# The low halves of the last query pieces, made on GpSimd behind the gathers instead of on VectorE

## The chip, the cores and the metric

The kernel runs on one core of one Trainium2 chip. The metric is the device time of one execution in microseconds (us), the median over runs. Engines are named as the profile names them: PE (TensorE matmul), PEld (its weight load), DVE (VectorE), ACT (ScalarE), POOL (GpSimd), SP (SyncE, which here only issues DMAs).

## The reference, cut to what matters

One transformer block on 256 tokens of width 2048 in float32: differential attention, sparse attention, cross-attention, and last a feed-forward layer that looks up experts. Only the last part matters here:

```python
q = (xc @ wq).reshape(B, C, PEER_HEADS, PEER_DQ)          # 2048 x 2048 query matrix
s1, s2 = q[..., :half] . keys1,  q[..., half:] . keys2    # 8 heads
v1, i1 = lax.top_k(s1, 16);  v2, i2 = lax.top_k(s2, 16)
sc, ci = lax.top_k(v1 + v2 (all pairs), 16)
e = i1[ci // 16] * 128 + i2[ci % 16]                      # 16 experts of 16384 per token and head
a = gelu(einsum('bchkd,bcd->bchk', U[e], xc))
return einsum('bchk,bchkd->bcd', softmax(sc) * a, V[e])
```

So for each of 256 tokens and 8 heads, 16 rows of U and 16 rows of V, each of 2048 float32 numbers, are read from memory: 65,536 rows of 8 KB.

## The kernel before

**Weights in pieces.** Every matrix product runs in tiles of 512 output columns, a tile in 8 pieces of 256 input rows (a piece is 128 partitions x 1024 numbers, 512 KB). Float32 accuracy comes from a split: SP loads a raw piece into one of 4 slots of `wraw`; ACT copies it, rounded, into the high half of a slot of `ws` (line 1041, counted by `w_hi`); DVE subtracts that from the raw piece into the low half (`lo`, line 1422, counted by `w_split`); PE then does three matmuls for each of the 4 products (lines 626 to 628) and counts the piece in `w_used`. SP loads a slot again once `w_split` shows that its low half was made. The query matrix `peer_wq` is the last of the matrices: four tiles, `T_PQ` to `T_PQ + 3`.

**Units.** The expert layer is cut into 16 units, one for each head and half of the tokens. For a unit, `route` (on DVE) finds the 16 experts of each of 128 tokens and writes their numbers to `idx_u`. POOL then issues 16 gathers, each an indirect DMA of 128 rows of U (1 MB), into the 4 slots of `u_ring`; DVE multiplies each with the tokens and sums (`dot`, line 1826, counted by `dot_done`). So a gather may be issued when the dot four before it is done. The V rows are gathered in the same way into the 4 slots of `v_ring` and added up by PE (line 996).

**The overlap around the change.** The first units start before the queries of the later heads are known. While PE works on tiles `T_PQ + 1` to `T_PQ + 3`, units 0 and 1 run their U gathers and dots. DVE's order there is written out: dot 0, one low half, dot 1, one low half, and so on for 18 low halves (`pieces`); these are the pieces 6 to 23 of the 24 in the three tiles, since a low half is made three pieces (`AHEAD`) before PE needs it. POOL only issues gathers in this time: 16 of unit 0 (line 531), a small copy (line 552), 6 of unit 1 (line 542); then it waits until PE has used the last piece, and from there issues V and U gathers in turn (lines 548 and 542, later 531 and 536 in a loop) until the end.

Of the kernel before, what the change touches and what calls it, by code (L numbers as in the profile page):

```python
# [29 lines left out]
F32 = mybir.dt.float32  # L30
# [3 lines left out]
ALU = mybir.AluOpType  # L34
# [9 lines left out]
PIECES = 8  # L44
KS = KT // PIECES
WR = 4
AHEAD = 3
# [22 lines left out]
PH, PK, NKEYS = 8, 16, 128  # L70
# [6 lines left out]
T_KV, T_QKV, T_NG, T_BG, T_BR, T_WO, T_XQ, T_XO, T_PQ = 0, 2, 13, 14, 22, 26, 30, 31, 32  # L77
# [22 lines left out]
RING = 4  # L100
# [37 lines left out]
def block_program(nc, x, mem, positions, norm_mix_g, w_in, lq1, lk1, lq2, lk2, subln_g, cmp_pos, ck1, ck2,  # L138
# [3 lines left out]
    with ctx:  # L142
        def sb(name, shape, dt=F32):
            return ctx.enter_context(nc.sbuf_tensor(name, shape, dt))

        def sem(name):
            return ctx.enter_context(nc.semaphore(name))
# [6 lines left out]
        def at_kb(name, kb, shape, dt=F32):  # L154
            return nc.alloc_sbuf_tensor_at(name, shape, dt, offset=origin + int(kb * KB))

        wraw = at_kb("wraw", 0, [P, WR, KS, NW])
        gfin = at_kb("gfin", 0, [P, D])
        ws = at_kb("ws", 16, [P, WR, 2, KS, NW], F32R)
# [34 lines left out]
        u_ring = big[:, 0:RING * D].rearrange("p (r d) -> p r d", r=RING)  # L194
# [80 lines left out]
        idx_u = [sb(f"idx_u{i}", [P, PK], U32) for i in range(2)]  # L275
# [24 lines left out]
        w_hi, w_split, w_used = sem("w_hi"), sem("w_split"), sem("w_used")  # L300
# [17 lines left out]
        idx_ready, idx_v_ready = map(sem, ("idx_ready", "idx_v_ready"))  # L318

        pool_turns, pe_turns, dve_turns = map(sem, ("pool_turns", "pe_turns", "dve_turns"))  # L320
        u_landed = [sem(f"u_landed{r}") for r in range(RING)]
        v_landed = [sem(f"v_landed{r}") for r in range(RING)]
        dot_done, v_used, route_scores, route_exp, gelu_done, ga_ready, diag_ready, vacc_free, y_done = map(
            sem, ("dot_done", "v_used", "route_scores", "route_exp", "gelu_done", "ga_ready", "diag_ready", "vacc_free", "y_done"))
# [118 lines left out]
        def _(pool):  # L443
# [70 lines left out]
            def step(par, has_u, has_v, u):  # L514

                if has_v:
                    if not (isinstance(u, int) and u == 1):
                        pool.wait_ge(v_used, u * 16 + (RING - 32))
                        pool.sem_inc(pool_turns, 1)
                    nc.gpsimd.tensor_copy(idx_v[1 - par][:, :], idx_u[1 - par][:, :]).then_inc(idx_v_ready, 1)  # L520
                    pool.wait_ge(idx_v_ready, u)
                    pool.sem_inc(pool_turns, 1)
                if has_u:
                    pool.wait_ge(idx_ready, u + 1)
                    pool.sem_inc(pool_turns, 1)
                for j in range(PK):
                    r = j % RING
                    if has_u:
                        pool.wait_ge(dot_done, u * 16 + (j + 1))
                        pool.sem_inc(pool_turns, 1)  # L530
                        nc.gpsimd.indirect_dma_start(u_ring[:, r, :], None, peer_u[0],  # L531
                                                     bass.IndirectOffsetOnAxis(ap=idx_u[par][:, j:j + 1], axis=0)).then_inc(u_landed[r], 16)
                    if has_v:
                        pool.wait_ge(v_used, u * 16 + (j + 1 - 16))
                        pool.sem_inc(pool_turns, 1)
                        nc.gpsimd.indirect_dma_start(v_ring[:, r, :], None, peer_v[0],  # L536
                                                     bass.IndirectOffsetOnAxis(ap=idx_v[1 - par][:, j:j + 1], axis=0)).then_inc(v_landed[r], 16)

            def gather_u(j):

                pool.wait_ge(dot_done, 16 + j + 1)
                nc.gpsimd.indirect_dma_start(u_ring[:, j % RING, :], None, peer_u[0],
                                             bass.IndirectOffsetOnAxis(ap=idx_u[1][:, j:j + 1], axis=0)).then_inc(u_landed[j % RING], 16)
# [4 lines left out]
                nc.gpsimd.indirect_dma_start(v_ring[:, j % RING, :], None, peer_v[0],  # L548
                                             bass.IndirectOffsetOnAxis(ap=idx_v[0][:, j:j + 1], axis=0)).then_inc(v_landed[j % RING], 16)

            step(0, True, False, 0)
            nc.gpsimd.tensor_copy(idx_v[0][:, :], idx_u[0][:, :]).then_inc(idx_v_ready, 1)
            pool.wait_ge(idx_v_ready, 1)
            pool.wait_ge(idx_ready, 2)
            for j in range(U_LEAD):
                gather_u(j)
            pool.wait_ge(w_used, N_TILES * PIECES + WR)
            for j in range(U_LEAD, PK):
                gather_v(j - U_LEAD)
# [816 lines left out]
        def _(dve):  # L1376
# [41 lines left out]
            def lo(n, tile, cols=NW):  # L1418

                q = n + AHEAD  # L1420
                dve.wait_ge(w_hi, tile * PIECES + (q + 1))
                V.tensor_tensor(ws[:, q % WR, 1, :, 0:cols], wraw[:, q % WR, :, 0:cols], ws[:, q % WR, 0, :, 0:cols].bitcast(F32),  # L1422
                                ALU.subtract).then_inc(w_split, 1)
# [148 lines left out]
            with dve.Fori(0, N_G) as g:  # L1572
                link.loop(g, ATT_STEPS)
                for j in range(2):
                    CS, TC = ((4, 5), (8, 9))[j]
                    step = g * 2 + j
# [68 lines left out]
                    tile = step + T_BG  # L1645
# [171 lines left out]
            def route_weights(u, par):  # L1817
                dve.wait_ge(route_exp, u + 1)
                link(V.reciprocal(exs[:, 1:2], exs[:, 0:1]))
                link(V.tensor_scalar(gw[:, par, :], ex[:, :], exs[:, 1:2], None, ALU.mult))  # L1820

            def dot(u, par, j):
                r = j % RING
                dve.wait_ge(u_landed[r], u * 64 + 16 * (j // RING + 1))
                dve.wait_ge(dot_done, u * 16 + (j + RING))
                V.scalar_tensor_tensor(out=product, in0=u_ring[:, r, :], scalar=1.0, in1=xn3[:, par, :], op0=ALU.mult, op1=ALU.mult,  # L1826
                                       accum_out=dots[:, par, j:j + 1]).then_inc(dot_done, 1)

            def weigh(u, par):
                dve.wait_ge(gelu_done, u + 1)  # L1830
                V.tensor_tensor(ga[:, par, :], act_u[:, :], gw[:, par, :], ALU.mult).then_inc(ga_ready, 1)
# [13 lines left out]
            for n in range(3):  # L1845
                lo(n, T_PQ + 1)

            pieces = [(T_PQ + 1 + n // PIECES, n % PIECES) for n in range(3, 3 * PIECES - AHEAD)]
            for j in range(PK):
                dot(0, 0, j)  # L1850
                tile, n = pieces[j]
                lo(n, tile)

            def step(u, par, add, route_next):
                if add:
# [8 lines left out]

            for j in range(PK):
                dot(1, 1, j)
                for tile, n in pieces[PK + j:PK + j + 1]:
                    lo(n, tile)
                if j == 3:
                    route(2, scores[:, 512:768], 0)  # L1870
                if j == 5:
                    weigh(0, 0)
                    for hh in range(2):
                        dve.wait_ge(tp_free[hh], (G_PQ + 14) // 2 + 2)
                if j == 8:
                    route_weights(2, 0)
# [84 lines left out]
```

## Time and profile before

| | us |
|---|---|
| median of 3 runs | 2302.77 (2301.32 to 2305.63) |
| the profiled execution, its time | 2300.31 |
| its span, from the first to the last instruction | 2298.6 |
| PE busy | 1917.2 (83%) |
| DVE busy | 1379.8 (60%) |
| POOL busy | 699.4 (30%) |
| ACT busy | 624.9 (27%) |
| bytes moved by DMA | 700.74 MB, 305 GB/s over the span |

The profile is one execution. A busy share is an average over stages that have different limits, so the table alone doesn't tell what bounds the stretch of the change, from about 978 to 1047 us of the span.

### The profile page before, as it was taken

How to read it: one execution, taken by the hardware profiler on the slowest of the kernel's cores; microseconds unless marked ns; L12 is line 12 of the kernel's file. 1: busy time of each engine (PE TensorE's matmuls, PEld its weight loads, DVE VectorE, ACT ScalarE, POOL GpSimd, SP SyncE). 2: the span in 40 equal slices, each digit the busy share in tenths (PEclk: the TensorE clock that was granted, in tenths of full speed). 3: DMA queues.
4: the chain of work that ended last, by engine and by line, in shares of the span. 5: the costliest groups of instructions: out<-in, count | busy, mean ns of one | idle time of the engine just before them, and what ended most of it. 6: DMA issues, size and time to landing. Idle time of an engine off the chain costs nothing.

```text
span 2298.6 us, 23464 instructions
## 1 busy us (share of the span) xinstructions
PE 1917.2 (83%) x6767; PEld 1167.0 (51%) x6767; DVE 1379.8 (60%) x2221; ACT 624.9 (27%) x1096; POOL 699.4 (30%) x613
## 2 busy tenths in 40 slices
PE   6999989999999998887877777777777777777777
PEld 5888877777778786774322222322223232233222
DVE  5544546676756555787456656655664665566544
ACT  4544445555544344442111110111011011111101
POOL 1000000000000000135455455455545554555532
PEclk9999999999989999999999999999999999999998
DMA  7566743333335663599999999999999999999997
GB/s 263 171 186 201 221 134 93 109 109 110 109 122 183 225 199 104 174 390 368 407 422 417 422 412 417 422 422 422 421 422 422 422 422 422 422 422 421 422 422 321
DMA packets 159129, 700.74 MB, mean 305 GB/s; under 512 B 15424, under 2 KB 19552, under 8 KB 92400
## 3 DMA queue, kind: packets, MB, share of 16 engines
q0 software_dynamic: 74144, 537.32, 56.5%
q1 hardware_dynamic: 84944, 162.94, 22.8%
q8 instruction: 18, 0.29, 0.1%
q14 instruction: 23, 0.19, 0.0%
HBM read 698.11 MB, written 2.10 MB: 305 GB/s over the span
## 4 chain that ended last, share of the span: by engine, by line
PE 41%; DMA 35%; issue 11%; DVE 9%; ACT 2%; POOL 1%; DVEq 0%; SPq 0%; POOLq 0%; ACTq 0%
DMA v_ring<-in_peer_v_dram,idx_v 18%; DMA big<-in_peer_u_dram,idx_u 13%; PE banks L626 10%; PE banks L628 9%; PE banks L627 9%; PE banks L996 6%; DVE big L1826 2%; PE banks L723 2%; PE banks L742 2%; PE banks L612 1%; DMA wraw<-in_peer_wq_dram 1%; ACT ws L1041 1%; DVE ws L1422 1%; DVE vmem L1781 1%; PE banks L733 1%
## 5 line engine op out<-in xcount | busy, mean ns | idle before, releaser
L996 PE MATMUL banks<-v_ring,kxT 128*128 128x512 f32 x1920 | 895.7, 612 | 293.5 <-DMA v_ring<-in_peer_v_dram,idx_v 246.4
L1826 DVE SCALAR_TENSOR_TENSOR big<-big,xn 128x2048 f32<-128x2048 f32 x256 | 586.8, 2292 | 384.0 <-DMA big<-in_peer_u_dram,idx_u 381.5
L996 PEld LDWEIGHTS banks<-v_ring,kxT 128*128 128x128 f32 x1920 | 352.0, 192 | 836.5 <-issue 586.3
L1422 DVE TENSOR_TENSOR ws<-wraw,ws 128x1024 fp32r<-128x1024 f32 (+1 forms) x288 | 345.0, 1202 | 238.9 <-ACT ws L1041 236.5
L531 POOL DMA_INDIRECT big<-in_peer_u_dram,idx_u x240 | 336.9, 1404 | 292.9 <-PE banks L996 102.8
L1041 ACT ACTIVATE ws<-wraw 128x1024 fp32r<-128x1024 f32 (+1 forms) x288 | 296.8, 1035 | 314.8 <-PE banks L628 232.2
L626 PE MATMUL banks<-ws,xr 128*128 128x512 f32 x864 | 348.6, 404 | 15.8 <-DVE ws L1422 11.6
L536 POOL DMA_INDIRECT v_ring<-in_peer_v_dram,idx_v x224 | 257.4, 1149 | 298.0 <-PE banks L996 253.9
L628 PE MATMUL banks<-ws,xr 128*128 128x512 f32 x864 | 340.1, 394 | 0.0
L627 PE MATMUL banks<-ws,xr 128*128 128x512 f32 x864 | 340.0, 394 | 0.0
L1345 ACT ACTIVATE kxT<-ident,ga 128x128 f32<-128x128 f32 x240 | 88.7, 396 | 650.2 <-PE banks L996 639.3
L626 PEld LDWEIGHTS banks<-ws,xr 128*128 128x128 f32 x864 | 164.6, 190 | 56.8 <-DVE ws L1422 8.7
L628 PEld LDWEIGHTS banks<-ws,xr 128*128 128x128 f32 x864 | 164.2, 190 | 35.4
L627 PEld LDWEIGHTS banks<-ws,xr 128*128 128x128 f32 x864 | 164.7, 191 | 32.0
L477 POOL TENSOR_TENSOR rstd<-msq,nhalf 128x1 f32<-128x1 f32 x9 | 4.9, 557 | 374.5 <-DVE msq L1409 304.4
L508 POOL TENSOR_TENSOR ms<-ms,nhalf 128x2 f32<-128x2 f32 x8 | 5.5, 692 | 273.0 <-DVE ms L1604 273.0
L626 PE MATMUL banks<-ws,orr 128*128 128x512 f32 x192 | 78.1, 407 | 2.8 <-ACT big L1072 2.3
L627 PE MATMUL banks<-ws,orr 128*128 128x512 f32 x192 | 76.7, 400 | 0.0
L628 PE MATMUL banks<-ws,orr 128*128 128x512 f32 x192 | 76.7, 399 | 0.0
L1836 DVE TENSOR_TENSOR h<-banks,h 128x2048 f32<-128x2048 f32 x15 | 34.4, 2291 | 59.1 <-PE banks L996 59.1
L488 POOL COPY att<-big 128x256 f32<-128x256 f32 x8 | 4.8, 644 | 196.8 <-DVEq L1542 196.8
L1292 ACT ACTIVATE ex<-sc,nsc 128x16 f32<-128x16 f32 x16 | 4.9, 307 | 209.6 <-DVE nsc L1798 209.6
(261 smaller groups left out, 1542.2 us busy)
## 6 DMA issues: line engine op xcount, KB each, us to landing
wraw<-in_w_in_dram SPq DMA_DIRECT2D x152, 512.0 KB
wraw<-in_w_out_dram SPq DMA_DIRECT2D x32, 512.0 KB
wraw<-in_peer_wq_dram SPq DMA_DIRECT2D x32, 512.0 KB
wraw<-in_w_xkv_dram SPq DMA_DIRECT2D x16, 512.0 KB
wraw<-in_w_branch_da_dram SPq DMA_DIRECT2D x16, 512.0 KB
wraw<-in_w_branch_nsa_dram SPq DMA_DIRECT2D x16, 512.0 KB
wraw<-in_w_xq_dram SPq DMA_DIRECT2D x8, 512.0 KB
wraw<-in_w_xo_dram SPq DMA_DIRECT2D x8, 512.0 KB
```

The lines of the kernel that those rows point to most:

```text
L531: nc.gpsimd.indirect_dma_start(u_ring[:, r, :], None, peer_u[0], bass.IndirectOffsetOnAxis(ap=idx_u[par][:, j:j + 1], axis=0)).then_inc(u_ ...
L536: nc.gpsimd.indirect_dma_start(v_ring[:, r, :], None, peer_v[0], bass.IndirectOffsetOnAxis(ap=idx_v[1 - par][:, j:j + 1], axis=0)).then_in ...
L626: nc.tensor.matmul(dst, hi, w_h, start=(n == first and k == 0), stop=False)
L627: nc.tensor.matmul(dst, hi, w_l, start=False, stop=False)
L628: last = nc.tensor.matmul(dst, lo, w_h, start=False, stop=(n == final and k == KS - 1))
L723: last = nc.tensor.matmul(B[4 + u % 2][:, m * nk:(m + 1) * nk], q, k, start=True, stop=True)
L742: last = nc.tensor.matmul(dst, a, v, start=(n == 0), stop=(n == len(terms) - 1))
L996: last = nc.tensor.matmul(B[4 + n], diag[:, r, :], v_ring[:, r, n * NW:(n + 1) * NW], start=(j == 0), stop=(j == PK - 1))
L1041: A(ws[:, q % WR, 0, :, 0:cols], wraw[:, q % WR, :, 0:cols], ACT.Copy).then_inc(w_hi, 1)
L1345: A(diag[:, j % RING, :], ident[:, :], ACT.Copy, scale=ga[:, par, j:j + 1]).then_inc(diag_ready, 1)
L1422: V.tensor_tensor(ws[:, q % WR, 1, :, 0:cols], wraw[:, q % WR, :, 0:cols], ws[:, q % WR, 0, :, 0:cols].bitcast(F32), ALU.subtract).then_in ...
L1826: V.scalar_tensor_tensor(out=product, in0=u_ring[:, r, :], scalar=1.0, in1=xn3[:, par, :], op0=ALU.mult, op1=ALU.mult, accum_out=dots[:, p ...
```

## The change

The 18 low halves of `pieces` leave DVE's stream, and POOL makes them. In unit 0, POOL issues gathers 0 to 3, waits until DVE has made the six low halves that stay with it, and from gather 3 on makes one low half behind each gather (13 of them); the other 5 stand behind the first five gathers of unit 1. A gather still waits for its dot, a low half for the high half of its piece (`w_hi`). SP and PE wait on the same count `w_split`, to which POOL now adds.

```diff
-            step(0, True, False, 0)
+            pieces = [(T_PQ + 1 + n // PIECES, n % PIECES) for n in range(3, 3 * PIECES - AHEAD)]
+
+            def lo(n, tile):
+
+                q = n + AHEAD
+                pool.wait_ge(w_hi, tile * PIECES + (q + 1))
+                nc.gpsimd.tensor_tensor(ws[:, q % WR, 1, :, :], wraw[:, q % WR, :, :], ws[:, q % WR, 0, :, :].bitcast(F32),
+                                        ALU.subtract).then_inc(w_split, 1)
+
+            pool.wait_ge(idx_ready, 1)
+            for j in range(PK):
+                pool.wait_ge(dot_done, j + 1)
+                nc.gpsimd.indirect_dma_start(u_ring[:, j % RING, :], None, peer_u[0],
+                                             bass.IndirectOffsetOnAxis(ap=idx_u[0][:, j:j + 1], axis=0)).then_inc(u_landed[j % RING], 16)
+                if j == RING - 1:
+                    pool.wait_ge(w_split, (T_PQ + 1) * PIECES + WR + 3 + AHEAD)
+                if j >= RING - 1:
+                    tile, n = pieces[j - RING + 1]
+                    lo(n, tile)
             nc.gpsimd.tensor_copy(idx_v[0][:, :], idx_u[0][:, :]).then_inc(idx_v_ready, 1)
             pool.wait_ge(idx_v_ready, 1)
             pool.wait_ge(idx_ready, 2)
             for j in range(U_LEAD):
                 gather_u(j)
+                if j < len(pieces) - PK + RING - 1:
+                    tile, n = pieces[PK - RING + 1 + j]
+                    lo(n, tile)
...
-            pieces = [(T_PQ + 1 + n // PIECES, n % PIECES) for n in range(3, 3 * PIECES - AHEAD)]
             for j in range(PK):
                 dot(0, 0, j)
-                tile, n = pieces[j]
-                lo(n, tile)
...
             for j in range(PK):
                 dot(1, 1, j)
-                for tile, n in pieces[PK + j:PK + j + 1]:
-                    lo(n, tile)
```

On POOL, from the last instruction ahead of unit 0 to the first V gather, there stand now (`idx_u` and `idx_v` hold the row numbers of the gathers, `big` holds `u_ring`):

```order
L477 TENSOR_TENSOR rstd<-msq,nhalf 128x1 x4
L531 DMA big<-in_peer_u_dram,idx_u 128x2048 x16
L552 COPY idx_v<-idx_u 128x16
L542 DMA big<-in_peer_u_dram,idx_u 128x2048 x6
L548 DMA v_ring<-in_peer_v_dram,idx_v 128x2048
```

Of the change, the first rows of the same place, with the counts that each waits for:

```order
L563 DMA big<-in_peer_u_dram,idx_u 128x2048 [waits dot_done,idx_ready]
L563 DMA big<-in_peer_u_dram,idx_u 128x2048 [waits dot_done] x3
L557 TENSOR_TENSOR ws<-wraw,ws 128x1024 [waits w_hi,w_split]
L563 DMA big<-in_peer_u_dram,idx_u 128x2048 [waits dot_done]
L557 TENSOR_TENSOR ws<-wraw,ws 128x1024 [waits w_hi]
```

The block of 16 gathers is broken up: from the fourth on, a subtraction over 128x1024 numbers stands between each two gathers, and so on to the fifth gather of unit 1 (line 542).

On DVE, from the weights of unit 1 to the route of unit 2, there stand now, with dots and low halves in turn (17 more such pairs are left out at the dots):

```order
L1819 RECIPROCAL exs<-exs 128x1
L1820 TENSOR_SCALAR gw<-ex,exs 128x16
L1422 TENSOR_TENSOR ws<-wraw,ws 128x1024 x3
L1826 SCALAR_TENSOR_TENSOR big,dots<-big,xn_61 128x2048
L1422 TENSOR_TENSOR ws<-wraw,ws 128x1024
...
L1826 SCALAR_TENSOR_TENSOR big,dots<-big,xn_61 128x2048 x2
L1789 COPY vmem<-big 128x256
```

And of the change (1840, 1841, 1443, 1847 and 1810 are the same lines, moved by 21):

```order
L1840 RECIPROCAL exs<-exs 128x1
L1841 TENSOR_SCALAR gw<-ex,exs 128x16
L1443 TENSOR_TENSOR ws<-wraw,ws 128x1024 x3
L1847 SCALAR_TENSOR_TENSOR big,dots<-big,xn_61 128x2048 x20
L1810 COPY vmem<-big 128x256
```

The 20 dots now stand one behind another, with nothing between them but their own waits for gathered rows.

## Rows read from the trace of the kernel before

**Rows 1.** The page: DMA by 40 slices, and the chain that ended last.

```profile
DMA  7566743333335663599999999999999999999997
GB/s 263 171 186 201 221 134 93 109 109 110 109 122 183 225 199 104 174 390 368 407 422 417 422 412 417 422 422 422 421 422 422 422 422 422 422 422 421 422 422 321
...
PE 41%; DMA 35%; issue 11%; DVE 9%; ACT 2%; POOL 1%; DVEq 0%; SPq 0%; POOLq 0%; ACTq 0%
```

**Rows 2.** Windows: stretch, its length, busy us (instructions) of each engine, clock, DMA.

```profile
core 0: us, PE busy (x) PEld busy (x) DVE busy (x) ACT busy (x) POOL busy (x), PEclk, DMA share, GB/s
975.00:980.00 5.00, 4.58 (x13) 3.69 (x14) 5.00 (x6) 1.06 (x1) 0.00 (x0) 0.66 0.77 261
980.00:985.00 5.00, 5.00 (x24) 4.14 (x23) 5.00 (x5) 2.12 (x2) 2.14 (x2) 1.00 0.86 288
985.00:990.00 5.00, 5.00 (x24) 4.14 (x23) 5.00 (x6) 1.06 (x1) 1.28 (x2) 1.00 1.02 418
1005.00:1010.00 5.00, 5.00 (x24) 4.14 (x23) 3.96 (x4) 3.19 (x3) 0.94 (x1) 1.00 1.05 399
1045.00:1050.00 5.00, 5.00 (x24) 4.14 (x23) 4.90 (x6) 0.00 (x0) 1.68 (x1) 1.00 0.92 360
1160.00:1200.00 40.00, 29.57 (x64) 11.50 (x64) 21.37 (x21) 3.69 (x7) 23.99 (x21) 1.00 1.01 422
```

**Rows 3.** Waits from 979 to 1047 us, ACT: us in total, times, longest.

```profile
ACT ws L1041 <- DMA wraw<-in_peer_wq_dram: 28.9, 10, 4.9
```

**Rows 4.** DVE's groups from 979 to 1047 us: busy, mean ns, idle before.

```profile
L1826 DVE SCALAR_TENSOR_TENSOR big<-big,xn 128x2048 f32<-128x2048 f32 x19 | 43.3, 2281 | 0.0
L1422 DVE TENSOR_TENSOR ws<-wraw,ws 128x1024 fp32r<-128x1024 f32 x18 | 21.9, 1218 | 8.3 <-ACT ws L1041 8.3
```

**Rows 5.** DVE's timeline: start, us, what; the first and last of the 18 low halves.

```profile
979.77 1.22 DVE L1422 TENSOR_TENSOR ws<-wraw,ws 128x1024 fp32r<-128x1024 f32 x1
...
1045.38 1.22 DVE L1422 TENSOR_TENSOR ws<-wraw,ws 128x1024 fp32r<-128x1024 f32 x1
```

**Rows 6.** Timeline of POOL and DVE at 481 us, in the attention stage.

```profile
481.08 0.40 POOL L499 COPY att<-big 128x256 f32 x1
...
481.42 1.48 DVE L1422 TENSOR_TENSOR ws<-wraw,ws 128x1024 fp32r<-128x1024 f32 x1
481.43 0.40 POOL L502 COPY att<-big 128x256 f32 x1
481.77 1.29 POOL L504 COPY att<-big 128x128 f32 x1
483.01 0.29 POOL L505 COPY att<-big 128x128 f32 x1
```

**Rows 7.** Timeline of DVE and POOL at 1064 us: dots and gathers.

```profile
1064.53 2.29 DVE L1826 SCALAR_TENSOR_TENSOR big<-big,xn 128x2048 f32<-128x2048 f32 x1
1064.69 2.94 POOL L542 DMA_INDIRECT big<-in_peer_u_dram,idx_u  x1 [6.35 <-DVE big L1826]
1066.74 0.08 DVE L1826 DVE_READ_ACCUMULATOR big<-big,xn 128x1 f32 x1
...
1066.96 2.29 DVE L1826 SCALAR_TENSOR_TENSOR big<-big,xn 128x2048 f32<-128x2048 f32 x1
...
1067.94 2.13 POOL L548 DMA_INDIRECT v_ring<-in_peer_v_dram,idx_v  x1 [0.31 <-issue]
1069.18 0.08 DVE L1826 DVE_READ_ACCUMULATOR big<-big,xn 128x1 f32 x1
```

**Rows 8.** All U gathers of line 531: ns min/median/max.

```profile
L531 POOL DMA_INDIRECT big<-in_peer_u_dram,idx_u x240: 933/938/3016, 959.9 to 2222.7; - x120
```

**Rows 9.** DMA issues: KB each, median us from issue to landing.

```profile
gfin<-in_norm_final_g_dram SPq DMA_DIRECT2D x1, 1024.0 KB, 4.8
```

**Rows 10.** POOL's timeline at the end of the stretch, with the wait before.

```profile
1052.35 0.94 POOL L548 DMA_INDIRECT v_ring<-in_peer_v_dram,idx_v  x1 [4.94 <-PE banks L628]
```

## The prediction, made before the change was run

> **What bounds the kernel now.** I read the page first. Its row of 40 slices shows DMA at 0.9 or more from the 18th slice to the end, and the chain that ended last gives DMA 35% and PE 41%, DVE 9%, POOL 1% [rows 1]. So the second half of the kernel is a stream of gathers, and a window in it, 1160 to 1200 us, shows what the stream can do: share 1.01 and 422 GB/s [rows 2]. The bytes to be gathered are fixed. What happens earlier changes the end only by the time in which the DMA engines stand idle, or in which they do work sooner.
>
> The stretch of the change lies at the start of this stream. In its windows DMA is full or nearly so (1.02, 1.05; the first two, 0.77 and 0.86, and the last, 0.92, have the gaps) [rows 2]. A gather is 128 rows of 8 KB, 1.049 MB, so 2.48 us at 422 GB/s; a raw piece is 0.524 MB, 1.24 us; one of each is 3.73 us. DVE's 18 low halves start at 979.77 and at 1045.38 us [rows 5], 17 steps of 3.86 us. That is the pace of the DMA, though a dot and a low half need only 2.28 + 1.22 us [rows 4]. The waits say the same: in this time ACT waits 28.9 us for raw pieces to land [rows 3], and DVE stands idle 8.3 us for the high halves behind them [rows 4]. **DVE's arithmetic is thus not what limits the stretch**, and taking work off it can give back little.
>
> **What the change removes.** 18 low halves, 21.9 us of DVE, and with them the 8.3 us for which DVE waited on ACT [rows 4]. Since DMA sets the pace, this is worth at most the DMA gaps: (1 - 0.77) x 5 + (1 - 0.86) x 5 = 1.9 us at the start of the stretch [rows 2], and 17 x (3.86 - 3.73) = 2.2 us in it. About 4 us in all, if POOL's part cost nothing.
>
> **What it adds.** 18 subtractions over 128x1024 numbers on POOL, each between two gathers. No row shows this operation on POOL, so I bound its length X. A copy takes 0.40 us for 256 columns and 0.29 us for 128 [rows 6]: 0.11 us for 128 columns more, so 0.29 + 7 x 0.11 = 1.06 us for 1024 columns of one operand. That is the lower end, since the subtraction has two. If each operand takes its turn, the slope doubles: 0.18 + 8 x 0.22 = 1.94 us. The upper end is eight separate copies of 256 columns, 3.2 us. I take 2.0 us, by the doubled slope, since the copies are the nearest rows. The Trainium skill (GPSIMD Engine Reference, section 3.1) gives 4497 ns for a two-input addition of 2048 columns on this engine; half of it, 2.25 us, would be an estimate by that page, and no run here shows it. By that figure the sum below would grow by 17 x 0.25 = 4 us.
>
> **What it collides with.** Rows at 481 us decide this. POOL reads SBUF in a row of copies when DVE starts a low half: DVE's subtraction takes 1.48 us where it takes 1.22 elsewhere [rows 5, 6]. The next POOL copy, of 128 columns, then takes 1.29 us where its twin takes 0.29 [rows 6]: it stood until DVE was through. So a DVE instruction with two operands in SBUF and a POOL instruction that reads SBUF go one after the other, whichever is first. A dot has two such operands as well, and it holds up even the short reading of row numbers by a gather: the gather that starts at 1064.69 ends at 1067.63, 0.89 us behind the dot's end at 1066.74, and the next ends at 1070.07, again 0.89 us behind the dot's end at 1069.18 [rows 7]. Alone, a gather's issue takes 0.93 us, and the longest took 3.02 [rows 8].
>
> **A step of POOL after the change**, counted from the end of a subtraction: a gap of 0.3 us before the next issue [rows 7], the gather (0.94 us), a gap, the subtraction X, and in between, exclusive with both, one dot of 2.21 us up to its end [rows 7], since in the steady state each gather lets one dot run. If the dot is ready when the subtraction ends, it goes first, and the gather is held until 0.89 us behind it: 2.21 + 0.89 + 0.30 + 2.0 = 5.4 us. If it becomes ready just after the gather has read its numbers, it runs beside the rest of the issue: 0.30 + 2.21 + 2.0 = 4.5 us. If it comes just before the subtraction would start, it is 1.5 + 2.21 + 2.0 = 5.7 us. A 1 MB transfer lands 4.8 us after its issue [rows 9]. So a gather issued 1.24 us into one step lands at 6.0, which is some 0.8 us into the next one; the dot then runs from 0.8 to 3.0, the subtraction to 5.0. With a little for handing over I take **5.2 us, against 3.86 now**.
>
> **What waits behind it.** POOL's queue: a gather stands behind each subtraction, and DVE's next dot waits for that gather. SP's queue: a raw slot is loaded again only when the count of low halves rises, which POOL now sets. PE: it needs a piece in 12 matmuls, 2.5 us at full clock (24 in 5 us [rows 2]), so it waits for pieces. The clock was 0.66 in the window where PE started again after a pause [rows 2]; at half clock a piece takes 5.0 us, still under 5.2, so this costs one piece at the end at most. POOL's wait for its first subtraction (the six low halves that stay on DVE, done as now before 979.77) holds up nothing: gather 4 needs dot 0, which ends no sooner.
>
> **The sum.** 17 x (5.2 - 3.86) = 22.8 us. The stretch moves the same gathers and pieces as before, so this is DMA idle time, and no work behind it can hide it, since DMA is full from there to the end [rows 1]. Two smaller terms are left out: four landed gathers let two dots go in each of the first two steps (about +3 us); and the 5.7 us from the last low half's end to the first V gather, of which POOL waits 4.94 for PE [rows 5, 10], shrinks when PE has no backlog (about -3 us). The profiled execution took 2300.31 us, so 2323; its time lies 2.5 us below the median of the runs. **I forecast 2324 us, slower.** A measurement of this kernel can tell about 0.2%, 4.6 us, from no change.
>
> With X at 1.06, the three cases are 4.5, 3.6 (DMA then sets 3.73) and 4.8 us, 4.2 in the middle: +6 us. With X at 3.2 and the middle 6.4 us: 17 x 2.54 = +43 us.
>
> **The rivals.** (a) Faster: POOL's subtraction and the dots don't exclude each other, because this form reads otherwise than a copy. Then POOL's step is 0.94 + 0.30 + 2.0 + 0.30 = 3.54 us, DMA's 3.73 is the pace, and the 4 us above come back: 2296 to 2298. It decides where POOL's step with all its waits stays under 3.86 us. Against it stand rows 6 and 7. (b) The gathers are not held by dots, only the subtractions are: the step is 2.21 + 2.0 + 0.3 = 4.5 us, 17 x 0.64 = +11 us, 2312. Rows 7 speak against it. The Trainium skill (SBUF — State Buffer, "Who interferes with whom") says that a subtraction-like VectorE operation was not seen to stall GpSimd's DMAs, and infers that writing descriptors needs another interface than such an operation takes. By that rule this rival would hold; the trace shows an issue that took 2.94 us beside a dot [rows 7]. (c) The same: X near 1.1 and dots that fall into the gaps, 3.7 to 4.1 us a step, within 4 us of 2302. (d) Worse: X at 3 or more, or PE at half clock with its waits on the path: 2345 or more.
>
> **Chances.** My forecast, 2316 to 2344: 0.65. (b) 0.14, (c) 0.08, (a) 0.06, (d) 0.07. So faster 0.06, same 0.08, slower 0.86. The range leaves out (a), (c) and (d), and takes in (b): 2306 to 2344.
>
> **What would show it.** Right: POOL rows of 2 us and more for the subtraction, longer where a dot runs; dots that take more than 2.28 us with the wait in them; starts of the low halves about 5.2 us apart, the last near 1068 instead of 1045; DMA at 0.7 to 0.8 in windows between 985 and 1070, and full behind. Wrong: subtraction and dot overlapping at their usual lengths, steps near 3.8 us, or a stretch that ends later while the gather stream behind it is not later.

## The result, and the profile after

The changed kernel takes **2326.53 us** (median of 4 runs, 2323.89 to 2328.82); the kernel before takes 2302.05 (4 runs, 2300.73 to 2305.63). The ratio is 1.0104, with a 95% interval from 1.0089 to 1.0118: slower by 24.5 us.

The profiled execution of the changed kernel took 2328.82 us, the slowest of its four; that of before took 2300.31, less than any of its four, so the two traces lie 28.5 us apart. A part of that is not the change's: the first U gather is issued at 961.0 us in the one and at 959.9 in the other [rows 8].

The page after shows the DMA slices, their GB/s, and the chain that ended last:

```profile
DMA  7567743334345663588999999999999999999997
GB/s 260 172 180 207 217 125 100 109 108 114 111 127 171 232 199 99 191 294 322 401 419 417 421 415 420 422 421 420 421 421 420 421 421 422 421 421 422 422 422 315
...
PE 41%; DMA 34%; issue 10%; DVE 8%; POOL 4%; ACT 2%; SPq 1%; DVEq 0%; POOLq 0%; ACTq 0%
```

Set beside [rows 1], only slices 18 and 19 differ much: 294 and 322 GB/s, where before they held 390 and 368. From the 20th on both kernels run at the same rate. The chain has 4% on POOL where it had 1%. On this page the change shows in its own stretch alone. Windows of the trace after show the same closer (columns as in [rows 2]):

```profile
985.00:990.00 5.00, 5.00 (x24) 4.13 (x22) 4.79 (x5) 2.13 (x2) 4.99 (x2) 1.00 0.82 259
1010.00:1015.00 5.00, 3.22 (x9) 2.51 (x10) 4.90 (x3) 1.06 (x1) 4.82 (x3) 0.77 0.94 313
1030.00:1035.00 5.00, 1.22 (x5) 0.70 (x4) 2.17 (x3) 1.06 (x1) 4.83 (x3) 0.82 0.71 250
1070.00:1075.00 5.00, 3.20 (x13) 2.29 (x11) 4.90 (x5) 0.00 (x0) 4.98 (x2) 0.93 0.52 169
1085.00:1090.00 5.00, 0.00 (x0) 0.00 (x0) 4.79 (x9) 1.91 (x3) 1.76 (x3) 0.78 1.01 421
...
960.00:1130.00 170.00, 126.27 (x428) 84.84 (x429) 124.30 (x149) 41.16 (x58) 129.13 (x63) 0.86 0.86 320
```

In the first four windows POOL is busy for 4.8 of 5 us and more, and DMA moves 169 to 313 GB/s where from 985 us on it moved 360 to 418 [rows 2]. From 1085 us it is full. The last row is the balance of the stretch; the same window of the trace before reads:

```profile
960.00:1130.00 170.00, 138.48 (x485) 91.00 (x486) 117.79 (x170) 45.35 (x67) 69.32 (x56) 0.92 0.97 380
```

60 GB/s less for 170 us are 10.2 MB that are still to be moved afterwards; at 422 GB/s [rows 2] that is 24 us. So 24 of the 28.5 us between the two traces are DMA bandwidth that lay idle here and could not be made up behind it.

What POOL did, from its timeline after (start, us, what; the idle time before in brackets):

```profile
980.99 2.92 POOL L557 TENSOR_TENSOR ws<-wraw,ws 128x1024 fp32r<-128x1024 f32 x1 [13.59 <-ACT ws L1062]
984.07 2.83 POOL L563 DMA_INDIRECT big<-in_peer_u_dram,idx_u  x1 [0.15 <-issue]
986.91 3.82 POOL L557 TENSOR_TENSOR ws<-wraw,ws 128x1024 fp32r<-128x1024 f32 x1
...
993.73 3.75 POOL L557 TENSOR_TENSOR ws<-wraw,ws 128x1024 fp32r<-128x1024 f32 x1
997.63 0.95 POOL L563 DMA_INDIRECT big<-in_peer_u_dram,idx_u  x1 [0.15 <-issue]
998.60 2.40 POOL L557 TENSOR_TENSOR ws<-wraw,ws 128x1024 fp32r<-128x1024 f32 x1
1001.16 2.83 POOL L563 DMA_INDIRECT big<-in_peer_u_dram,idx_u  x1 [0.16 <-issue]
1004.00 2.36 POOL L557 TENSOR_TENSOR ws<-wraw,ws 128x1024 fp32r<-128x1024 f32 x1
1006.52 2.83 POOL L563 DMA_INDIRECT big<-in_peer_u_dram,idx_u  x1 [0.16 <-issue]
1009.37 2.35 POOL L557 TENSOR_TENSOR ws<-wraw,ws 128x1024 fp32r<-128x1024 f32 x1
...
1072.32 3.75 POOL L557 TENSOR_TENSOR ws<-wraw,ws 128x1024 fp32r<-128x1024 f32 x1
...
1080.68 0.94 POOL L548 DMA_INDIRECT v_ring<-in_peer_v_dram,idx_v  x1 [3.50 <-PE banks L649]
```

And DVE's timeline in the same steps:

```profile
998.44 4.72 DVE L1847 SCALAR_TENSOR_TENSOR big<-big,xn 128x2048 f32<-128x2048 f32 x1 [3.15 <-DMA big<-in_peer_u_dram,idx_u]
1003.09 0.08 DVE L1847 DVE_READ_ACCUMULATOR big<-big,xn 128x1 f32 x1
1004.77 3.75 DVE L1847 SCALAR_TENSOR_TENSOR big<-big,xn 128x2048 f32<-128x2048 f32 x1 [1.60 <-DMA big<-in_peer_u_dram,idx_u]
1008.45 0.08 DVE L1847 DVE_READ_ACCUMULATOR big<-big,xn 128x1 f32 x1
```

Read the two timelines together. The subtraction of 998.60 runs to 1001.00. A dot that was given to DVE at 998.44 ends at 1003.09, 2.09 us behind the subtraction: its arithmetic was done in these 2.09 us, and the rest of its 4.72 us is waiting, which the profile shows inside the instruction. The gather of 1001.16 ends at 1003.99, 0.90 us behind the dot's end, and the next subtraction starts at 1004.00. The following step repeats it: subtraction to 1006.36, dot to 1008.45, gather to 1009.35. The first of the two steps is 2.40 + 2.09 + 0.90 + 0.01 = 5.40 us, and nothing in it overlaps but the gather's issue and the dot. From the first subtraction to the last, 980.99 to 1072.32, the 17 steps take 5.37 us each on average. In some of them the dot holds the subtraction and not the gather, as in the rows of 993.73 (3.75 us) and 997.63 (0.95 us); that step is 4.87 us.

The groups of this stretch (980 to 1077 us) give the counts:

```profile
L1847 DVE SCALAR_TENSOR_TENSOR big<-big,xn 128x2048 f32<-128x2048 f32 x20 | 72.5, 3623 | 21.9 <-DMA big<-in_peer_u_dram,idx_u 21.1
L557 POOL TENSOR_TENSOR ws<-wraw,ws 128x1024 fp32r<-128x1024 f32 x18 | 53.1, 2949 | 13.9 <-ACT ws L1062 13.6
```

A dot's mean went from 2281 ns [rows 4] to 3623. The waits in the same stretch (us in total, times, longest) name what is late behind it, PE's weights and DVE's gathers:

```profile
PEld banks L647 <- POOL ws L557: 27.0, 12, 4.2
...
PE banks L647 <- POOL ws L557: 21.4, 12, 3.8
DVE big L1847 <- DMA big<-in_peer_u_dram,idx_u: 21.1, 11, 3.2
```

### The profile page after: what moved, and what is told of

It reads as the page before. It is cut to its first block, busy times and chain, and to the rows that moved or that the text cites. A ratio compares the mean times of both kernels' runs of the same rounds, so it can differ in the third digit from the quotient of the medians.

```text
span 2327.1 us, 23449 instructions
## 1 busy us (share of the span) xinstructions
PE 1931.4 (83%) x6767; PEld 1173.7 (50%) x6767; DVE 1388.7 (60%) x2203; ACT 625.1 (27%) x1096; POOL 772.3 (33%) x631
## 4 chain that ended last, share of the span: by engine, by line
PE 41%; DMA 34%; issue 10%; DVE 8%; POOL 4%; ACT 2%; SPq 1%; DVEq 0%; POOLq 0%; ACTq 0%
DMA v_ring<-in_peer_v_dram,idx_v 17%; DMA big<-in_peer_u_dram,idx_u 14%; PE banks L647 9%; PE banks L649 9%; PE banks L648 9%; PE banks L1017 6%; PE banks L744 2%; POOL ws L557 2%; PE banks L763 2%; DVE big L1847 1%; PE banks L633 1%; POOL big L563 1%; DVE vmem L1802 1%; PE banks L754 1%; ACT ws L1062 1%
## 5 line engine op out<-in xcount | busy, mean ns | idle before, releaser
L1847 DVE SCALAR_TENSOR_TENSOR big<-big,xn 128x2048 f32<-128x2048 f32 x256 | 613.6, 2397 | 409.0 <-DMA big<-in_peer_u_dram,idx_u 405.6
L1443 DVE TENSOR_TENSOR ws<-wraw,ws 128x1024 fp32r<-128x1024 f32 (+1 forms) x270 | 322.8, 1200 | 233.6 <-ACT ws L1062 231.0
L531 POOL DMA_INDIRECT big<-in_peer_u_dram,idx_u x224 | 320.3, 1430 | 229.5 <-PE banks L1017 110.7
L647 PE MATMUL banks<-ws,xr 128*128 128x512 f32 x864 | 354.9, 411 | 38.5 <-POOL ws L557 21.4
L648 PE MATMUL banks<-ws,xr 128*128 128x512 f32 x864 | 345.0, 399 | 0.0
L649 PE MATMUL banks<-ws,xr 128*128 128x512 f32 x864 | 344.9, 399 | 0.0
L647 PEld LDWEIGHTS banks<-ws,xr 128*128 128x128 f32 x864 | 166.7, 193 | 85.3 <-POOL ws L557 27.0
L649 PEld LDWEIGHTS banks<-ws,xr 128*128 128x128 f32 x864 | 167.2, 194 | 36.8
L648 PEld LDWEIGHTS banks<-ws,xr 128*128 128x128 f32 x864 | 167.5, 194 | 32.8
```

Of the source, the lines that this page charges most:

```text
L647: nc.tensor.matmul(dst, hi, w_h, start=(n == first and k == 0), stop=False)
L648: nc.tensor.matmul(dst, hi, w_l, start=False, stop=False)
L649: last = nc.tensor.matmul(dst, lo, w_h, start=False, stop=(n == final and k == KS - 1))
```

## The experiments

The theory: POOL's subtraction and gather each stand against a dot with two operands in SBUF, so the three go one after the other. Its rivals: the order of POOL's queue alone (a subtraction that waits for a high half stands before a gather), or the subtraction's plain length. Each experiment is a median of 12 runs. The first four were compared with the kernel before at 2303.11 us (35 runs), the last three at 2304.03 (29 runs).

**1. The tokens of the first dots are read from PSUM.** POOL keeps all 18 subtractions and their order. ACT copies the tokens of unit 0 into four PSUM banks that are free then, and the 16 dots of unit 0 read them there (`vacc` is the four banks together), so a dot has one operand in SBUF.

```diff
             route_softmax(0)
+            for q in range(4):
+                A(B[4 + q], xn3[:, 0, q * NW:(q + 1) * NW], ACT.Copy).then_inc(tok_ready, 1)
             route_softmax(1)
...
-                V.scalar_tensor_tensor(..., in1=xn3[:, par, :], ...
+                V.scalar_tensor_tensor(..., in1=vacc if isinstance(u, int) and u == 0 else xn3[:, par, :], ...
...
+            dve.wait_ge(tok_ready, 4)
```

> The changed kernel, but the tokens of unit 0 are copied by ACT into four PSUM banks that are free then, and the 16 dots of unit 0 read them there; the result is the same. A dot then has one operand in SBUF. Theory (a dot with two SBUF operands and POOL's subtraction exclude each other, and the dot holds the gather too): the 13 subtractions of unit 0 come at the pace of the DMA, 3.7 to 3.9 us a step instead of 5.37, dots back at 2.28 us, issues at 0.95 us; 13 x 1.5 = 20 us come back: 2302 to 2309. Rival (a gather that stands behind a subtraction in POOL's queue comes too late, whatever the ports do): the step stays at 5.2 to 5.4 and the time at 2322 to 2329.

Measured: 2308.29 us, ratio 1.0022 (1.0011 to 1.0033). POOL's timeline:

```profile
980.99 2.40 POOL L558 TENSOR_TENSOR ws<-wraw,ws 128x1024 fp32r<-128x1024 f32 x1 [13.58 <-ACT ws L1063]
983.54 0.96 POOL L564 DMA_INDIRECT big<-in_peer_u_dram,idx_u  x1 [0.16 <-issue]
984.52 2.42 POOL L558 TENSOR_TENSOR ws<-wraw,ws 128x1024 fp32r<-128x1024 f32 x1
...
1025.64 2.36 POOL L558 TENSOR_TENSOR ws<-wraw,ws 128x1024 fp32r<-128x1024 f32 x1 [1.19 <-ACT ws L1063]
...
1034.56 2.41 POOL L558 TENSOR_TENSOR ws<-wraw,ws 128x1024 fp32r<-128x1024 f32 x1 [5.17 <-ACT ws L1063]
...
1046.08 2.83 POOL L543 DMA_INDIRECT big<-in_peer_u_dram,idx_u  x1 [0.16 <-issue]
```

The same subtraction, the same queue, and a gather takes 0.96 us instead of 2.83. The first step is 3.53 us; the 12 steps of unit 0 (980.99 to 1025.64) take 3.72 each, the pace of the DMA. DVE's groups (980 to 1050 us) part the two kinds of dot:

```profile
L1850 DVE SCALAR_TENSOR_TENSOR big<-big,banks 128x2048 f32<-128x2048 f32 x16 | 36.6, 2287 | 18.0 <-DMA big<-in_peer_u_dram,idx_u 17.6
L1850 DVE SCALAR_TENSOR_TENSOR big<-big,xn 128x2048 f32<-128x2048 f32 x3 | 8.5, 2820 | 7.9 <-DMA big<-in_peer_u_dram,idx_u 7.8
```

From PSUM (banks) a dot takes 2287 ns, from SBUF (xn) still 2820. Of the 24 us some 19 are gone: the theory's side. What is left lies in unit 1, where the dots still read xn and the gather at 1046.08 takes 2.83 us again, and where a subtraction waits 5.17 us for its high half with a gather behind it; runs 5 to 7 take these up. The Trainium skill (SBUF — State Buffer, "Who interferes with whom") states the rule that a VectorE instruction with two SBUF inputs and a GpSimd instruction that reads SBUF exclude each other, and that a VectorE instruction with at most one SBUF input, outside its two-port modes, does not contend with GpSimd. This run agrees with both halves: 2820 ns a dot from xn, 2287 from the banks.

**2. The same edit on the kernel before**, as a control: is a dot that reads PSUM worth anything in itself?

> The kernel before with the same edit, tokens of unit 0 in PSUM, as the control. Theory: DMA sets the pace there, so little changes: 2299 to 2304, gathers issued in 0.94 us instead of 1.14 to 1.68. Rival (the dots' own reading is dear and PSUM is cheaper in itself): faster by some 10 us here as well.

Measured: 2303.06 us, ratio 1.0001 (0.9988 to 1.0013): nothing, so what run 1 gave back is not PSUM's own. One detail of the expectation failed. The issues did not fall to 0.94 us (POOL's timeline):

```profile
988.60 1.14 POOL L532 DMA_INDIRECT big<-in_peer_u_dram,idx_u  x1 [2.20 <-DVE big L1829]
...
998.63 1.60 POOL L532 DMA_INDIRECT big<-in_peer_u_dram,idx_u  x1 [2.20 <-DVE big L1829]
```

In that kernel the low halves run on DVE behind each dot, and they have two operands in SBUF too. DVE's timeline shows that these are what still holds the gathers:

```profile
987.71 1.22 DVE L1425 TENSOR_TENSOR ws<-wraw,ws 128x1024 fp32r<-128x1024 f32 x1
...
998.19 1.23 DVE L1425 TENSOR_TENSOR ws<-wraw,ws 128x1024 fp32r<-128x1024 f32 x1 [0.37 <-ACT ws L1042]
```

Both gathers end 0.81 us behind the low half under which they start (988.93 and 989.74, 999.42 and 1000.23). Of the 18 gathers of this stretch (979 to 1047 us), 14 start under a low half and end 0.80 to 0.84 us behind it; the other four take 0.94 us.

**3. POOL writes, and reads nothing.** A memset takes the place of the subtraction, so the 18 low halves are left out of the computation.

```diff
-                nc.gpsimd.tensor_tensor(ws[:, q % WR, 1, :, :], wraw[:, q % WR, :, :], ws[:, q % WR, 0, :, :].bitcast(F32),
-                                        ALU.subtract).then_inc(w_split, 1)
+                nc.gpsimd.memset(ws[:, q % WR, 1, :, :].bitcast(F32), 0.0).then_inc(w_split, 1)
```

> The changed kernel, but POOL writes zeros into the 18 low halves and reads nothing (the low halves are left out of those products). Theory: an instruction that only writes is not excluded by a dot, so dots stay at 2.28 us, the writing is about 1 us, the step is DMA's: 2297 to 2304. Rival (the queue order): each gather still stands behind a POOL instruction that waits for the high half; 2315 or more.

Measured: 2299.0 us, ratio 0.9987 (0.9974 to 0.9999). The groups from 979 to 1050 us:

```profile
L1846 DVE SCALAR_TENSOR_TENSOR big<-big,xn 128x2048 f32<-128x2048 f32 x20 | 45.8, 2292 | 24.1 <-DMA big<-in_peer_u_dram,idx_u 23.8
...
L557 POOL MEMSET ws<- 128x1024 f32 x18 | 17.3, 962 | 30.3 <-ACT ws L1061 30.2
...
L542 POOL DMA_INDIRECT big<-in_peer_u_dram,idx_u x6 | 13.7, 2288 | 1.0 <-issue 0.6 <-POOL idx_v L569 0.3
```

Beside an instruction that only writes, the dots keep 2292 ns, though both their operands lie in SBUF. The queue order is that of the changed kernel, and it costs nothing here. The gathers of unit 1 are still held by dots (2288 ns, where 0.94 us is had alone), and that costs nothing by itself either. And the run gives the other half of the balance: with DVE relieved of 18 low halves and POOL's work nearly free, the kernel gains 0.13% by the ratio, some 3 us, and 4.1 us by the medians. That is about all the change could have brought; the prediction said about 4.

**4. POOL copies the raw piece**, one operand instead of two; the values of these low halves are thus others.

```diff
-                nc.gpsimd.tensor_tensor(ws[:, q % WR, 1, :, :], wraw[:, q % WR, :, :], ws[:, q % WR, 0, :, :].bitcast(F32),
-                                        ALU.subtract).then_inc(w_split, 1)
+                nc.gpsimd.tensor_copy(ws[:, q % WR, 1, :, :], wraw[:, q % WR, :, :]).then_inc(w_split, 1)
```

> The changed kernel, but POOL copies the raw piece into the low half instead of subtracting (one operand; the values of those low halves are wrong). By the copies of 128 and 256 columns it takes 1.06 us. Theory: still excluded by dots, so the step is 5.37 less the 1.3 us by which the instruction is shorter, 4.0 to 4.2: 2304 to 2309, dots stretched by about 1 us where they meet it. Rival (only the length of POOL's own work counts, 1.06 + 0.95 + 0.3 = 2.3 us, below DMA's 3.73): dots at 2.28 us and 2298 to 2302.

Measured: 2304.48 us, ratio 1.0002 (0.9991 to 1.0013). The copies in POOL's timeline, two of 18:

```profile
991.11 1.05 POOL L557 CAST ws<-wraw 128x1024 fp32r<-128x1024 f32 x1
...
1008.96 2.83 POOL L557 CAST ws<-wraw 128x1024 fp32r<-128x1024 f32 x1
```

and the groups from 979 to 1080 us:

```profile
L1846 DVE SCALAR_TENSOR_TENSOR big<-big,xn 128x2048 f32<-128x2048 f32 x25 | 66.0, 2638 | 23.8 <-DMA big<-in_peer_u_dram,idx_u 22.9
...
L557 POOL CAST ws<-wraw 128x1024 fp32r<-128x1024 f32 x18 | 28.0, 1554 | 16.4 <-ACT ws L1061 16.3
```

The exclusion is there on both sides: a copy stretches from 1.05 to 2.83 us, and the dots' mean from 2281 ns [rows 4] to 2638. Yet the loss that the theory expected beside it is not to be told from nothing: the steps are 3.90 us (17 from 981.23 to 1047.48), against 3.86 in the kernel before, the pace of the DMA. So in this stretch exclusion has a price only once the step it makes passes the pace of the DMA, and here the length of POOL's work decides that.

**5. Only the five low halves of unit 1 go to POOL**; the 13 of unit 0 stay on DVE, and POOL waits until these are made before its first.

```diff
...
             for j in range(PK):
                 dot(0, 0, j)
+                for tile, n in pieces[j:j + 1] if j < PK - RING + 1 else []:
+                    lo(n, tile)
```

> One part of the change alone: the 13 low halves of unit 0 stay on DVE, POOL makes only the 5 of unit 1, behind the first five gathers of unit 1. Theory: each of these five steps costs 5.37 less 3.86 = 1.5 us, so 5 x 1.5 = 7.5 us, 2307 to 2312. Rival (the loss comes from the start, where four landed gathers meet the first subtractions, or from a fixed cost): 2302 to 2305.

Measured: 2309.52 us, ratio 1.0026 (1.0015 to 1.0037), some 6 us for five subtractions. POOL's timeline:

```profile
1039.21 3.87 POOL L557 TENSOR_TENSOR ws<-wraw,ws 128x1024 fp32r<-128x1024 f32 x1 [9.84 <-ACT ws L1059]
1043.22 0.96 POOL L542 DMA_INDIRECT big<-in_peer_u_dram,idx_u  x1
...
1057.86 2.36 POOL L557 TENSOR_TENSOR ws<-wraw,ws 128x1024 fp32r<-128x1024 f32 x1
```

The time came out within what was expected, but not in the way expected. The five subtractions start 4.66 us apart on average (1039.21 to 1057.86) and not 5.37: four steps, 0.80 above 3.86 each, are 3.2 us. And here the rival has a part in it: POOL waits 9.84 us for a high half, and the gather of 1043.22 waits behind it. The windows show the hole in the DMA stream behind that wait, and a second one among the held dots and gathers (columns as in [rows 2]):

```profile
1040.00:1045.00 5.00, 5.00 (x24) 4.14 (x23) 0.82 (x2) 2.12 (x2) 4.84 (x3) 1.00 0.08 20
1055.00:1060.00 5.00, 2.94 (x12) 2.10 (x12) 4.20 (x3) 0.00 (x0) 4.96 (x2) 1.00 0.36 100
```

How the 6 us divide between the two, this run can't say exactly.

**6. Run 1, with the five subtractions of unit 1 on DVE**, two ahead of each of unit 1's first dots.

```diff
...
             for j in range(PK):
+                if j == 0:
+                    dve.wait_ge(w_split, (T_PQ + 1) * PIECES + WR + 3 + AHEAD + PK - RING + 1)
+                for tile, n in pieces[PK - RING + 1 + 2 * j:PK - RING + 3 + 2 * j]:
+                    lo(n, tile)
                 dot(1, 1, j)
```

> The 13 low halves of unit 0 on POOL with the tokens of unit 0 in PSUM; the last 5 go back to DVE, ahead of the first three dots of unit 1. The result is the same. Theory: what the run with tokens in PSUM still lost (5 us) came from the 5 steps of unit 1, whose dots have two SBUF operands, and from a gather of unit 1 that stood 5 us behind a subtraction that waited for its high half. Without them: 2299 to 2304, the time of before. Rival (the 13 steps still cost something): 2306 to 2310.

**7. Run 1, with the first four dots of unit 1 on PSUM as well**, and all 18 subtractions on POOL. ACT copies the tokens of unit 1 when the dots of unit 0 are through with the banks.

```diff
+                    if isinstance(i, int) and n == 2:
+                        act.wait_ge(dot_done, 16 + RING)
+                        for q in range(4):
+                            A(B[4 + q], xn3[:, 1, q * NW:(q + 1) * NW], ACT.Copy).then_inc(tok_ready, 1)
...
+            dve.wait_ge(tok_ready, 8)
             for j in range(PK):
                 dot(1, 1, j)
```

> All 18 on POOL, and the tokens of unit 1 are copied into the same PSUM banks for its first four dots too, so that none of the 20 dots meets a subtraction at the shared port. The result is the same. Theory: steps of 3.55 to 3.75 us throughout; what is left is the 5 us for which the second gather of unit 1 stands behind a subtraction that waits for its high half: 2301 to 2306, between the run with 16 dots in PSUM (2308) and before.

Measured: 2304.27 us, ratio 1.0002 (0.9992 to 1.0013) for run 6, and 2304.06, ratio 1.0000 (0.9989 to 1.0011) for run 7. Run 7 in DVE's groups (980 to 1050 us) and POOL's timeline:

```profile
L1854 DVE SCALAR_TENSOR_TENSOR big<-big,banks 128x2048 f32<-128x2048 f32 x19 | 43.5, 2287 | 25.5 <-DMA big<-in_peer_u_dram,idx_u 21.3 <-ACT banks L1297 3.9
```

```profile
1035.42 2.40 POOL L558 TENSOR_TENSOR ws<-wraw,ws 128x1024 fp32r<-128x1024 f32 x1 [4.88 <-ACT ws L1063]
```

Run 7 has the changed kernel's subtractions and queue, a wait of 4.88 us for the high half among them, and loses nothing: **the whole 24 us go when the dots stop excluding POOL**. Neither run is faster than the kernel before. Run 3 says why: even with POOL's work nearly free, taking the low halves off DVE brought only 3 to 4 us, so DVE was not what limited the stretch.

## Why the prediction was right

**What bounds it.** That the stretch runs at the DMA's pace, so that relief of DVE is worth about 4 us at most, is borne out by run 3 (3 to 4 us).

**The length X.** Taken at 2.0 us, measured at 2.35 to 2.40 where nothing holds it. This is the term that was mis-sized: the doubled slope of the small copies fell short. The lower end, 1.06 us for one operand, was met by run 4's copy at 1.05; a second operand costs more than a second turn, 2.37 / 1.05 = 2.3 times. The Trainium skill (GPSIMD Engine Reference, section 3.1) gave 2.25 us as an estimate by half of its figure for 2048 columns; the trace lies 0.10 to 0.15 above it.

**The step.** Taken at 5.2 us from three cases (5.4, 4.5, 5.7), measured at 5.37 over the 17 steps, and at 5.24 over the 15 behind the start (993.73 to 1072.32). Ten of these 15 are the first case, 5.35 to 5.40 us, as in the two steps taken apart above: a dot is waiting when the subtraction ends and goes first, and the gather ends 0.90 us behind it (0.89 predicted). The other five, 4.87 to 5.23 us, have a held subtraction of 3.75 to 3.81 us and a free gather, as at 993.73: the second case, longer by the 0.37 that X is longer. The third case was not seen. In the first case the inner terms were off in opposite directions: the dot takes 2.09 us and not 2.21, the gap ahead of the subtraction is 0.01 and not 0.30, and X is 0.37 more. So a mean between the cases was right, but not by the argument given for it, in part luck: the prediction let a gather land 4.8 us after its issue, a time taken from a DMA of another kind, whereas the dot that waited for the gather of 997.63 starts at 1004.77, 7.14 us after it.

**The sum.** Predicted 17 x (5.2 - 3.86) = 22.8 us; the trace has 17 x (5.37 - 3.86) = 25.7, and the medians lie 24.5 apart. The last low half begins at 1072.32, where about 1068 was named as a sign. That it would be DMA idle time which nothing behind can hide is what the balance of the window says (24 us). Of the two terms left out, the start is there: the first two steps, 980.99 to 993.73, take 12.74 us, 2.0 more than two mean steps (predicted about 3). The end is smaller than thought: 4.6 us from the last subtraction's end (1076.07) to the first V gather, 1.1 less than the 5.7 of before (predicted 3 less).

**PE at a lower clock.** The granted clock shows 0.77 and 0.82 in the windows of 1010 and 1030 us, where PE has little to do. It waits there for POOL's low halves (27.0 and 21.4 us in the waits), so it is not the bound. Predicted as the cost of one piece at the end at most, and no run shows one.

**The rivals.** (a) falls: the dots do exclude the subtraction. (b), 4.5 us a step because gathers aren't held, falls with the gathers at 2.83 us. The Trainium skill's sentence behind it (SBUF — State Buffer, "Who interferes with whom"), by which a subtraction-like VectorE operation was not seen to stall GpSimd's DMAs, does not hold for the issue of this kernel's gathers: dots hold it (2.83 us), and so do VectorE's own subtractions (run 2). Run 1 frees it from the dots by taking one operand out of SBUF. (c) needed X near 1.1, and run 4, a copy of 1.05 us, shows that it would then have come true: no loss that can be measured. (d) was not reached. Open stays how run 5's 6 us divide. The 5 us that run 1 still lost point to the held dots of unit 1 rather than to its wait for a high half, since run 7 keeps nearly the same wait (4.88 us and 5.17) and has no loss.

## What to carry to other kernels

Before work is moved off a busy engine, look at what ends its waits: here the transfers did, and 22 us of work taken off VectorE were worth 3 to 4. In these traces, work on GpSimd that reads SBUF did not run beside a VectorE instruction with two operands in SBUF, and a gather's issue was held by one under which it started; add the lengths up as one chain and compare the sum with the pace of what bounds the stretch. If the pairing can't be avoided, one operand in PSUM took the exclusion away here, but that gave back only what the exclusion cost.

## What was not expected of the hardware

The wait of a held VectorE instruction stands inside its own duration, so that DVE looks busy: 3623 ns a dot, 4.72 us in the row shown, for 2.29 us of work. In 1010 to 1015 us DVE is busy for 4.90 us with three records.

An instruction with one SBUF operand was held as well. This copy of 256 columns on DVE, which in run 3 takes 288 ns, ends 0.15 us behind the last subtraction (1072.32 + 3.75); from DVE's timeline after:

```profile
1073.80 2.42 DVE L1810 COPY vmem<-big 128x256 f32<-128x256 f32 x1
```

So the dots that read PSUM escape the exclusion, and this plain copy did not. One such row was seen, and no run was made on it; whether it falls under the exception named at run 1, no row shows.
